# mLSTM and S5 hybrid layer on eight cores: gated branches transposed apart, S5 read-out moved inside a product, loads and start reordered

## Chip, cores and metric

One Trainium2 chip, eight cores, one program launched once on all eight with no exchange between them. The metric is the device time in microseconds of the slowest core. TensorE is called PE below, VectorE DVE, ScalarE ACT, GpSimd POOL, and SyncE's queue of transfers SP.

## The reference

One layer (DEPTH is 1, D is 1024) for a prompt of 512 tokens and 8 single-token samples:

```
h = RMSNorm(x);  q,k,v,o,ig,fg,u,gA,gB = h @ w_in + b_in
hA  = mLSTM(q,k,v,ig,fg), 4 heads of 256, per-head RMSNorm;   yA = (sigmoid(o)*hA) @ w_a
yS  = S5(u): complex diagonal scan, then gelu, then yS*sigmoid(yS @ w_glu);   yB = yS @ w_b
x   = x + (sigmoid(gA)*yA + sigmoid(gB)*yB) @ w_out
x   = x + (silu(hf @ w_ff1) * (hf @ w_ff3)) @ w_ff2,  hf = RMSNorm(x)
y   = RMSNorm(x);  also the new mLSTM and S5 states of prompt and samples
```

## The kernel before

Each core owns 64 prompt tokens and one sample: T = 65 rows. All shared weights arrive as 140 **units** of 128 x 1024 float32 (512 KB), numbered in the order in which PE uses them: u (4), q (8), k (8), output gate o (8), gate B (8), v (8), gate A (8), A = w_a (8, units 52 to 59), GLU (2, units 60 and 61), B = w_b (4, units 62 to 65), OUT = w_out (8, units 66 to 73), then 66 of the FFN (74 to 139) in chunks of 512 hidden columns. SP issues the loads in one list, in order, each into a ring slot. `load(n)` (L533) waits until the slot's earlier unit is used, or, for a slot laid over other data, until that data is dead. Slot AFTER_S5 lies over the output matrices of the S5 branch, so the first OUT unit (66) waits for `y_done`, and every load behind it in the list waits too. Slots AFTER_MERGE (first used by unit 88) wait for `mixt_done`; AFTER_MEMORY (unit 80) for `c_done`.

A unit is used in one of two ways (`product`, L1331 and L1333). **Whole**: one float32 matmul per 512 columns, which leaves two records in the trace. **Split**: ACT copies the unit to a rounded high part (`ahead`, L601), DVE subtracts to get the low part (L918), and PE does three matmuls per 512 columns. `WHOLE` and `is_split` say which. High parts live in 4 buffers, so ACT may not start one before the unit four splits back is used. ACT and DVE carry `ahead(k)` calls at hand-chosen places in their streams.

The order on each engine is written out by hand. PE: gate logits as x arrives, `project_u(0)` and (1) with the sums of squares, q, `project_u(2)`, (3) with small products, k absorbed into q head by head (`turn_g`), tables and states of the S5 scan, scores, o, gate B, v, gate A, the key and value parts of the memory update (last line L1599). Then it waits for `scan_pool` and reads the S5 outputs (L1608, which ends in `y_done`), does A (`dense`, with four outer products L1615 between its units 4 and 5), GLU, the memory product (L1646), B, four more outer products, the transposes of the merged branches (L1353), a few clock-keeping matmuls (L1365), OUT, and the FFN.

POOL runs the S5 scan (L472 to L476) as one long chain from the last state eviction to `scan_pool`.

The merge is on DVE: mA = A times its gate, then per half mB = B times its gate (L1246) and mA = mA + mB (L1247), each waiting for the one before; PE transposes mA; DVE copies it out (L1250). `take_outer` on DVE (L1231) evicts the outer products. At the end the last unit of w_ff2 finishes two banks of 512 columns; DVE adds, ACT squares with accumulation, a root, a reciprocal, scaling, store.

Of the kernel before, what the change touches and what calls it, by code (L numbers as in the profile page):

```python
# [26 lines left out]
P = 128  # L27
# [60 lines left out]
CHUNKS = -(-F_TILES * P // CHUNK)  # L88

# [22 lines left out]
def ffn_count(kind, c):  # L112
# [74 lines left out]
T_BANKS = (4, 5, 3)  # L187
# [22 lines left out]
def build(nc, wst, xt, xtok, col_p, row_p, b_v, bias_gates, g_fin, wg, wk_part, wv_part, bz, cz, c_own, c_part, x_own,  # L210
          y_o, cp_o, cs_o, ns_o, m_o, s5_o):
    ctx = ExitStack()
    with ctx:
# [109 lines left out]
        xcol = sb("norm_columns", [T, 3])  # L323
# [187 lines left out]
        def _(sp):  # L511
            def load(n):
# [28 lines left out]
            load(AT_U[0])  # L541
            sp.dma_start(cp[:, N_COL_FIRST:], col_p[:, N_COL_FIRST:]).then_inc(col_in, 16)
            sp.dma_start(rp[:], row_p).then_inc(col_in, 16)
            load(AT_U[1])
            sp.dma_start(BZ[:].rearrange("p c q n -> p (c q n)"), bz).then_inc(bz_in, 16)
            load(AT_Q)
            load(AT_Q + 1)
            for n in range(AT_Q + 2, N_KT + 2):
                load(n)
# [36 lines left out]
        def _(act):  # L586
# [89 lines left out]
            def take_gs(h):  # L676
# [4 lines left out]
                act.copy(GS[h % 2][:, 512:1024], ps[0:T, (5, 1)[h % 2], :]).then_inc(gs_act, 1)  # L681
# [73 lines left out]

            act.wait_ge(y_raw, 1)
# [47 lines left out]
            act.wait_ge(x2_ready, 1)  # L804
            af(xsq2[:, 0:512], x1[:, 0:512], ACT.Square, accum_out=xcol[:, 2:3]).then_inc(x2_sq, 1)
            act.wait_ge(x2_ready, 2)
            own.do(af(xsq2[:, 512:1024], x1[:, 512:1024], ACT.Square, accum_out=xcol[:, 1:2]))
            act.wait_ge(x2_half, 1)
            af(xcol[:, 1:2], xcol[:, 1:2], ACT.Sqrt, bias=xcol[:, 2:3], scale=1.0 / D).then_inc(roots, 1)
            act.wait_ge(s5_pool, 4)  # L810
# [6 lines left out]
        def _(pool):  # L817
# [81 lines left out]
            pool.wait_ge(x2_ready, 2)  # L899
            pool.wait_ge(xo_in, 32)  # L900
            tt(xr[:, 512:1024], x1[:, 512:1024], gf[:, 512:1024], ALU.mult).then_inc(s5_pool, 1)  # L901

        @block.vector
        def _(dve):
# [85 lines left out]
            def take_gs(h):  # L990
# [4 lines left out]
                dve.tensor_copy(GS[h % 2][:, 0:512], ps[0:T, (4, 0)[h % 2], :]).then_inc(gs_dve, 1)  # L995
# [82 lines left out]
            ahead(N_KT + 4)  # L1078
            dve.wait_ge(qbk_done, 1)
            dve.tensor_copy(qbk[:], ps[:, 1, 0:H * T]).then_inc(qbk_ready, 1)  # L1080
            take_u(3)
# [121 lines left out]

            dve.wait_ge(y_done, 1)
# [5 lines left out]
            ahead(N_GLU + 2)  # L1210
# [3 lines left out]
            for j in range(2):  # L1214
                cols = slice(512 * j, 512 * j + 512)
                own.add(tt(mA[:, cols], ps[0:T, j, :], gA[:, cols], ALU.mult))
# [23 lines left out]
            for j in range(2):  # L1240
# [5 lines left out]
                own.do(tt(mB[:, cols], ps[0:T, 3 + j, :], gB[:, cols], ALU.mult))  # L1246
                tt(mA[:, cols], mA[:, cols], mB[:, cols], ALU.add).then_inc(mixb_ready, 1)  # L1247
# [52 lines left out]
            for j in range(2):  # L1300
                cols = slice(512 * j, 512 * j + 512)
                dve.wait_ge(half_done, j + 3)
                tt(x1[:, cols], x1[:, cols], ps[0:T, 6 + j, :], ALU.add).then_inc(x2_ready, 1)  # L1303
            dve.wait_ge(x2_sq, 1)
            ts(xcol[:, 2:3], xcol[:, 2:3], 1.0 / D, EPS, ALU.mult, ALU.add).then_inc(x2_half, 1)
            dve.wait_ge(x2_ready, 2)
# [6 lines left out]
        def _(pe):  # L1313
# [57 lines left out]
            for k in range(KC):  # L1371
                pe.wait_ge(xg_ready, k + 1)
                for half in range(2):
                    tokens = slice(HALF * half, HALF * half + HALF)
                    mm(ps[64 * half:64 * half + 32, 2, 0:HALF], WG[:, k, 0:32], XG[:, k, tokens], start=k == 0, stop=k == KC - 1)
                    last = mm(ps[64 * half + 32:64 * half + 36, 2, 0:HALF], WG[:, k, 32:36], XG[:, k, tokens], start=k == 0, stop=k == KC - 1)
                keep_clock(7, {0: 3, 1: 7, 3: 2}.get(k, 0))
                if k == KC - 1:
                    last.then_inc(gates_done, 1)
# [28 lines left out]

            def project_u(c):
# [3 lines left out]
                for k in range(KC):  # L1413
                    if (c, k) == (0, 4):
# [3 lines left out]
                    mm(ps[:, 4 + c % 2, 0:U_HALF], w[:, P * k:P * k + P], XG[:, k, 0:U_HALF], start=k == 0, stop=k == KC - 1)  # L1418
                    last = mm(ps[:, 6 + c % 2, 0:PAST + T - U_HALF], w[:, P * k:P * k + P], XG[:, k, U_HALF:PAST + T], start=k == 0, stop=k == KC - 1)  # L1419
                last.then_inc(unit_used, 1)  # L1420

            project_u(0)
# [28 lines left out]
            for h in range(H):  # L1451
                if h == 1:
                    pe.wait_ge(qbk_ready, 1)
# [3 lines left out]
                for e in range(NE):  # L1457
                    w = unit()
                    if h == 0 and e == 0:
                        pe.wait_ge(q_ready, 2)  # L1460
                    if h == 0 and e == 1:
                        pe.wait_ge(low_ready, QUERIES_PARTS)
                    for j in range(2):
                        if (h, e, j) == (0, 0, 1):
                            pe.wait_ge(u_ready, CT)
                        last = product(ps[0:T, (4, 0)[h % 2] + j, :], rows(qT)(NE * h + e), w, slice(512 * j, 512 * j + 512), e == 0, e == NE - 1)
# [137 lines left out]
            pe.wait_ge(scan_pool, 1)  # L1604
            for q in range(PAIRS):
# [255 lines left out]
```

## Time and profile before

| | us |
|---|---|
| median of 3 runs (lowest, highest) | 364.2 (363.61, 365.39) |
| the profiled execution, its own time | 365.68 |
| its span on the slowest core (core 5) | 363.9 |
| spans of the eight cores | 358.7 to 363.9 |
| PE / DVE / ACT / POOL busy | 339.8 / 254.2 / 196.2 / 137.1 |
| HBM read over the span | 84.41 MB |

Times of rows count from the start of a core's span. A row's L number is a line of the kernel before; idle time before an instruction is put in brackets with what ended it; the granted clock of TensorE (PEclk) is a share of 2.4 GHz.

### The profile page before, as it was taken

How to read it: one execution, taken by the hardware profiler on the slowest of the kernel's cores; microseconds unless marked ns; L12 is line 12 of the kernel's file. 1: busy time of each engine (PE TensorE's matmuls, PEld its weight loads, DVE VectorE, ACT ScalarE, POOL GpSimd, SP SyncE). 2: the span in 40 equal slices, each digit the busy share in tenths (PEclk: the TensorE clock that was granted, in tenths of full speed). 3: DMA queues.
4: the chain of work that ended last, by engine and by line, in shares of the span. 5: the costliest groups of instructions: out<-in, count | busy, mean ns of one | idle time of the engine just before them, and what ended most of it. 6: DMA issues, size and time to landing. Idle time of an engine off the chain costs nothing.

```text
span 363.9 us, 4702 instructions; the slowest of 8 cores (358.7 to 363.9 us)
## 1 busy us (share of the span) xinstructions
PE 339.8 (93%) x1739; PEld 219.6 (60%) x1739; DVE 254.2 (70%) x347; ACT 196.2 (54%) x280; POOL 137.1 (38%) x187
## 2 busy tenths in 40 slices
PE   8599999879999999999999559999999999999993
PEld 6287477547788488456557535665545555555671
DVE  2739999576829968225745924378676989898983
ACT  2635683595572344313553303425287878787874
POOL 2578501000059999999989950000000000000001
PEclk9999999998999999999999959998999999999998
DMA  7963692296247694799999329999999999999601
GB/s 175 316 230 107 203 312 74 71 267 183 60 142 234 195 310 189 225 323 327 302 319 349 124 13 314 303 349 269 348 280 319 335 344 340 296 317 344 239 0 31
DMA packets 23187, 86.21 MB, mean 237 GB/s; under 512 B 2688, under 2 KB 2944, under 8 KB 22524
## 3 DMA queue, kind: packets, MB, share of 16 engines
q1 hardware_dynamic: 22654, 84.46, 73.9%
q0 software_dynamic: 288, 1.22, 1.0%
q8 instruction: 14, 0.23, 0.3%
q10 hardware_dynamic: 222, 0.23, 0.2%
q14 instruction: 9, 0.07, 0.1%
HBM read 84.41 MB, written 1.48 MB: 236 GB/s over the span
## 4 chain that ended last, share of the span: by engine, by line
PE 58%; POOL 29%; DMA 3%; DVE 3%; ACT 3%; issue 2%; SPq 0%; POOLq 0%; DVEq 0%; ACTq 0%
PE ps L1333 32%; PE ps L1331 8%; POOL tree_product L472 8%; POOL s_states L476 6%; POOL tree_product L475 6%; POOL tree_cross L473 5%; PE ps L1418 4%; PE ps L1419 4%; POOL tree_cross L474 4%; DMA x_features<-xt 2%; PE ps L1495 2%; PE ps L1615 1%; ACT u_by_step L637 1%; PE ps L1353 1%; PE ps L1480 1%
## 5 line engine op out<-in xcount | busy, mean ns | idle before, releaser
L918 DVE TENSOR_TENSOR w_low<-w,w_high 128x1024 fp32r<-128x1024 f32 x105 | 141.8, 1377 | 35.8 <-ACT w_high L601 34.8
L601 ACT CAST w_high<-w 128x1024 fp32r<-128x1024 f32 x105 | 107.9, 1047 | 60.7 <-PE ps L1333 40.9
L1333 PE MATMUL ps<-w_high,rows_high 128*65 128x512 f32 (+1 forms) x124 | 52.0, 419 | 2.1 <-DVE w_low L918 2.1
L1333 PE MATMUL ps<-w_low,rows_high 128*65 128x512 f32 (+1 forms) x124 | 47.7, 385 | 0.0
L1333 PE MATMUL ps<-w_high,rows_low 128*65 128x512 f32 (+1 forms) x124 | 47.5, 383 | 0.0
L472 POOL TENSOR_TENSOR tree_product<-s_states,abar_powers 128x896 f32<-128x896 f32 (+11 forms) x16 | 25.4, 1585 | 49.1 <-ACT s_states L708 47.9
L901 POOL TENSOR_TENSOR x_normed<-x,g_final 65x512 f32<-65x512 f32 x1 | 1.3, 1253 | 103.5 <-DVE x L1303 103.5
L1333 PEld LDWEIGHTS ps<-w_high,rows_high 128*65 128x65 f32 x124 | 17.3, 139 | 15.5 <-issue 6.2
L1333 PEld LDWEIGHTS ps<-w_low,rows_high 128*65 128x65 f32 x124 | 17.2, 138 | 12.0 <-issue 3.2
L1333 PEld LDWEIGHTS ps<-w_high,rows_low 128*65 128x65 f32 x124 | 17.1, 138 | 10.7 <-issue 0.8
L476 POOL TENSOR_TENSOR s_states<-s_states,tree_product 128x896 f32<-128x896 f32 (+11 forms) x16 | 23.0, 1438 | 1.3
L475 POOL TENSOR_TENSOR tree_product<-tree_product,tree_cross 128x896 f32<-128x896 f32 (+11 forms) x20 | 20.7, 1035 | 1.6
L1418 PE MATMUL ps<-x_gained,w 128*128 128x257 f32 x64 | 20.5, 402 | 0.0
L1331 PE MATMUL ps<-w,h_own 128*65 128x512 f32 x44 | 20.4, 594 | 0.0
L1333 PE MATMUL ps<-w_high,h_own_high 128*65 128x512 f32 x42 | 20.0, 475 | 0.0
L1419 PE MATMUL ps<-x_gained,w 128*128 128x256 f32 x64 | 19.6, 387 | 0.0
L637 ACT COPY u_by_step<-u_before 32x224 f32<-32x224 f32 x28 | 16.6, 593 | 2.4 <-DVE u_own L965 1.7
L1333 PE MATMUL ps<-w_high,hidden_high 128*65 128x512 f32 x44 | 17.4, 395 | 0.0
L1333 PE MATMUL ps<-w_high,hidden_low 128*65 128x512 f32 x44 | 17.3, 393 | 0.0
L1333 PE MATMUL ps<-w_low,hidden_high 128*65 128x512 f32 x44 | 17.3, 393 | 0.0
L1333 PE MATMUL ps<-w_low,h_own_high 128*65 128x512 f32 x42 | 16.5, 393 | 0.0
L1333 PE MATMUL ps<-w_high,h_own_low 128*65 128x512 f32 x42 | 16.5, 393 | 0.0
(361 smaller groups left out, 609.8 us busy)
## 6 DMA issues: line engine op xcount, KB each, us to landing
w<-wst SPq DMA_DIRECT2D x140, 512.0 KB, 11.3
x_tokens<-xtok SPq DMA_DIRECT2D x1, 2048.0 KB
x_features<-xt SPq DMA_DIRECT2D x3, 512.0 KB, 9.5
c_own_sample<-c_own SPq DMA_DIRECT2D x1, 1024.0 KB, 9.4
v_part_weights<-wv_part SPq DMA_DIRECT2D x1, 1024.0 KB, 12.3
c_part_samples<-c_part SPq DMA_DIRECT2D x1, 1024.0 KB, 10.9
out_cs<-c_part_samples POOLq DMA_DIRECT2D x1, 1024.0 KB, 9.9
q_absorbed_tokens<-bias_gates SPq DMA_DIRECT2D x2, 260.0 KB
```

Source lines behind the costliest of these rows:

```text
L472: own.add(tt(prod, frm, a_re, ALU.mult))
L473: own.add(tt(cross[:, 0], frm[:, 1], a_ni, ALU.mult))
L474: own.do(tt(cross[:, 1], frm[:, 0], a_im, ALU.mult))
L475: own.do(tt(prod, prod, cross, ALU.add))
L476: own.do(tt(to, to, prod, ALU.add))
L601: act.copy(WH[HIGH_IN[i]][:], W[SLOT[n]][:]).then_inc(hi_ready, 1)
L637: return act.copy(by_pair[32 * j:32 * j + 32, q, cs, 0:NB], uP[32 * q:32 * q + 32, cs, j:PAST:STEP])
L918: return tt(to, whole, high.bitcast(F32), ALU.subtract)
L1331: return mm(out, rows[2], w[:, cols], start=start, stop=stop)
L1333: last = mm(out, rows[r], w[part][:, cols], start=start and t == 0, stop=stop and t == 2)
L1418: mm(ps[:, 4 + c % 2, 0:U_HALF], w[:, P * k:P * k + P], XG[:, k, 0:U_HALF], start=k == 0, stop=k == KC - 1)
L1419: last = mm(ps[:, 6 + c % 2, 0:PAST + T - U_HALF], w[:, P * k:P * k + P], XG[:, k, U_HALF:PAST + T], start=k == 0, stop=k == KC - 1)
```

## The change

- **Start.** The first u unit is loaded after the second piece of x, the second after the last piece, four q units ahead of the S5 input matrices. PE does step k - 1 of `project_u(0)` right behind gate step k; the squares move into `project_u(1)`; fewer clock-keeping matmuls.
- **Banks.** The absorbed queries of heads 0 and 2 go to banks 0 and 1, those of 1 and 3 to banks 4 and 5; the wait for u(3) moves from head 0 to head 1; DVE's copy of q times b_k moves ahead of a low part; the tables use banks 0, 1, 3.
- **Splits.** Units 32 (gate B), 48 (gate A), 70 (OUT) and the two whole units of w_ff3's first chunk become split.
- **Within A.** The S5 read-out goes from ahead of A to behind A's unit k = 5; the outer products 0, 1 go behind k = 4 and 2, 3 behind k = 6. ACT and DVE make the high and low parts of the rest of A and of GLU ahead of their waits for the S5 outputs.
- **Merge.** DVE's two additions go. PE multiplies mA and mB each by the identity, 8 matmuls per branch, and the second group accumulates on the first in the bank. Outer products 4, 5 stand behind these and 6, 7 behind k = 2 of OUT. The clock-keeping pair ahead of OUT goes. SP's AFTER_MERGE loads also wait for the last outer product.
- **End.** The last chunk's two w_ff2 units are both awaited, then used by columns: 512, 256, 256, the last 256 in bank 2; the adds, squares and POOL's product follow these pieces.

```
+WHOLE -= {N_GB + 4, N_GA + 4, N_OUT + 4}
-        return kind == "w2" or i % 2 == 1 or c > 0
+        return kind != "w1" or i % 2 == 1 or c > 0
...
                 elif SLOT[n] == AFTER_MERGE:
                     sp.wait_ge(mixt_done, 2)
+                    sp.wait_ge(outer_done, NS // 2)
...
+                if i == 1:
+                    load(AT_U[0])
+            load(AT_U[1])
...
# ScalarE and VectorE, ahead of their waits for the S5 outputs
+            ahead(N_GLU + 2)
             act.wait_ge(y_raw, 1)
...
+            ahead(N_GLU + 2)
             dve.wait_ge(y_done, 1)
...
-                own.do(tt(mB[:, cols], ps[0:T, 3 + j, :], gB[:, cols], ALU.mult))
-                tt(mA[:, cols], mA[:, cols], mB[:, cols], ALU.add).then_inc(mixb_ready, 1)
+                tt(mB[:, cols], ps[0:T, 3 + j, :], gB[:, cols], ALU.mult).then_inc(mixb_ready, 1)
...
+            for k in range(KC):
+                pe.wait_ge(xg_ready, k + 1)
...
+                keep_clock(7, {0: 3, 1: 3}.get(k, 0))
+                if k == 1:
+                    w_first = unit()
+                if k:
+                    u_step(0, k - 1, w_first)
...
-            pe.wait_ge(scan_pool, 1)
-            for q in range(PAIRS):
+            def s5_outputs():
+                pe.wait_ge(scan_pool, 1)
+                for q in range(PAIRS):
...
+            def within_a(k):
+                if k in (4, 6):
                     pe.wait_ge(k8_ready, 2)
                     pe.wait_ge(at_ready, KC)
+                    outer(k - 4)
+                    outer(k - 3)
+                if k == 5:
+                    s5_outputs()
...
+            for part, src in enumerate((mA, mB)):
+                for j in range(2):
+                    pe.wait_ge(mixb_ready, 2 * part + j + 1)
+                    for m in range(4 * j, 4 * j + 4):
+                        last = mm(bank(j)[:, m % 4, :], src[:, P * m:P * m + P], ident[0:T, 0:T], start=part == 0 and m % 4 == 0,
+                                  stop=part == 1, skip_group_check=True)
+                    if part == 1:
+                        last.then_inc(mixt_done, 1)
+            for b in range(NS // 2, NS // 2 + 2):
                 outer(b)
...
-            keep_clock(5, 2)
             pe.wait_ge(mixw_ready, 2)
-            dense((4, 5), rows(mixT), parts=MIX_PARTS, halves=True)
+            def last_outers(k):
+                if k == 2:
+                    for b in range(NS // 2 + 2, NS):
+                        outer(b)
+            dense((4, 5), rows(mixT), parts=MIX_PARTS, halves=True, between=last_outers)
...
+                if kind == "w2" and c == CHUNKS - 1:
+                    last_units.append(w)
+                    if len(last_units) == chunk_tiles(c):
+                        for a, b in LAST_COLS:
```

## Rows read from the trace of the kernel before

**Rows 1.** Spans and mean granted clock of cores 2 and 5

```profile
core 2: 361.2 us, clock 0.980
core 5: 363.9 us, clock 0.968
```

**Rows 2.** Timeline around the S5 read-out: start us, us, engine, line, op, tiles, count

```profile
198.04 7.50 DVE L918 TENSOR_TENSOR w_low<-w,w_high 128x1024 fp32r<-128x1024 f32 x3
...
199.84 5.08 PE L1599 MATMUL ps<-k_weighted,x_tokens 128*128 128x128 f32 x44
...
204.41 2.01 POOL L473 TENSOR_TENSOR tree_cross<-s_states,minus_im_powers 128x496 f32<-128x496 f32 x1
...
206.39 1.02 POOL L474 TENSOR_TENSOR tree_cross<-s_states,abar_powers 128x496 f32<-128x496 f32 x1
...
213.25 1.99 PE L1608 MATMUL ps<-s_states,c_blocks 128*32 128x65 f32 x64 [8.33 <-POOL s_final L507]
...
215.16 3.26 PE L1331 MATMUL ps<-w,heads 128*65 128x512 f32 x4
215.32 2.71 SPq L533 DMA_DIRECT2D w<-wst  x4
```

**Rows 3.** Busy us by engine in three stretches of core 5, granted clock, DMA share, GB/s

```profile
205.00:216.00 11.00, 2.75 (x65) 2.03 (x66) 6.17 (x12) 2.38 (x5) 9.30 (x7) 0.62 0.18 53
...
216.00:346.00 130.00, 129.87 (x561) 74.63 (x560) 99.81 (x108) 84.03 (x94) 1.63 (x3) 0.98 0.97 308
...
258.00:345.00 87.00, 86.89 (x390) 50.65 (x389) 73.18 (x71) 65.29 (x70) 0.00 (x0) 1.00 0.98 319
```

**Rows 4.** Weight loads (L533) of core 5: the one issued at 215.3, then the last two

```profile
DMA to landing us min/median/max: 5.2/5.2/5.2
...
L533 SPq DMA_DIRECT2D w<-wst x2: 1698/1742/1787, 324.6 to 326.3; - x2
...
DMA to landing us min/median/max: 18.7/19.0/19.2
```

**Rows 5.** The same of core 2: its last three weight loads

```profile
L533 SPq DMA_DIRECT2D w<-wst x3: 1174/1619/2821, 323.7 to 326.6; - x3
...
DMA to landing us min/median/max: 20.0/20.1/20.5
```

**Rows 6.** The chain that ended last, in order of time: start us, us, what

```profile
222.58 1.72 PE ps L1331 x4
...
240.68 4.14 PE ps L1333 x18
244.82 1.92 PE ps L1615 x8
246.74 0.78 PE ps L1353 x8
247.52 0.50 PE ps L1365 x4
...
248.04 3.17 PE ps L1331 x4
251.21 4.56 PE ps L1333 x18
```

**Rows 7.** Groups of L918 on DVE: first from 104 to 213 us, then from 282 to 352

```profile
L918 DVE TENSOR_TENSOR w_low<-w,w_high 128x1024 fp32r<-128x1024 f32 x22 | 42.4, 1960 | 17.9 <-ACT w_high L601 17.7
...
L918 DVE TENSOR_TENSOR w_low<-w,w_high 128x1024 fp32r<-128x1024 f32 x50 | 60.3, 1224 | 5.9 <-ACT w_high L601 5.0
```

**Rows 8.** Timeline of single engines: a low part at the start, two in OUT, a high part, PE's last matmul

```profile
33.13 1.22 DVE L918 TENSOR_TENSOR w_low<-w,w_high 128x1024 fp32r<-128x1024 f32 x1
...
249.62 2.36 DVE L918 TENSOR_TENSOR w_low<-w,w_high 128x1024 fp32r<-128x1024 f32 x2 [0.18 <-ACT w_high L601]
...
353.44 1.05 ACT L601 CAST w_high<-w 128x1024 fp32r<-128x1024 f32 x1
...
357.53 0.40 PE L1333 MATMUL ps<-w_high,hidden_low 128*65 128x512 f32 x1
```

More of the change, by code:

```diff
@@ L186 @@
 N_COL_FIRST = COL["ident"][0]
-T_BANKS = (4, 5, 3)
+T_BANKS = (0, 1, 3)
 HALF = SLOTS // 2
@@ L803, in _ @@
             af(sqj[:, 0:1], eps[0:T], ACT.Sqrt)
[L804 to L807, printed above, removed]
+            for j, (a, b) in enumerate(LAST_COLS):
+                act.wait_ge(x2_ready, j + 1)
+                last = af(xsq2[:, a:b], x1[:, a:b], ACT.Square, accum_out=xcol[:, 3 - j:4 - j])
+                if j < 2:
+                    last.then_inc(x2_sq, 1)
+            own.do(last)
             act.wait_ge(x2_half, 1)
             af(xcol[:, 1:2], xcol[:, 1:2], ACT.Sqrt, bias=xcol[:, 2:3], scale=1.0 / D).then_inc(roots, 1)
-            act.wait_ge(s5_pool, 4)
+            act.wait_ge(s5_pool, 5)
             act.wait_ge(rstd_ready, 2)
@@ L1369, in _ @@
             pe.wait_ge(wg_in, 16)
[L1371 to L1379, printed above, removed]
             def squares():
@@ L1417, in project_u @@
                         small_step(k)
[L1418 to L1422, printed above, removed]
+                    u_step(c, k, w)
+            for k in range(KC):
+                pe.wait_ge(xg_ready, k + 1)
+                for half in range(2):
+                    tokens = slice(HALF * half, HALF * half + HALF)
+                    mm(ps[64 * half:64 * half + 32, 2, 0:HALF], WG[:, k, 0:32], XG[:, k, tokens], start=k == 0, stop=k == KC - 1)
+                    last = mm(ps[64 * half + 32:64 * half + 36, 2, 0:HALF], WG[:, k, 32:36], XG[:, k, tokens], start=k == 0, stop=k == KC - 1)
+                if k == KC - 1:
+                    last.then_inc(gates_done, 1)
+                keep_clock(7, {0: 3, 1: 3}.get(k, 0))
[3 more added lines that the diff above has]
+                    u_step(0, k - 1, w_first)
+            u_step(0, KC - 1, w_first)
             project_u(1)
@@ L1463, in _ @@
                     for j in range(2):
[L1464 to L1466 removed]
+                        last = product(ps[0:T, (0, 4)[h % 2] + j, :], rows(qT)(NE * h + e), w, slice(512 * j, 512 * j + 512), e == 0, e == NE - 1)
                     last.then_inc(unit_used, 1)
@@ L1602, in _ @@
                     last.then_inc(at_done, 1)
-            pe.wait_ge(scan_pool, 1)
-            for q in range(PAIRS):
-                c, r = q // 4, 32 * (q % 4)
-                for part in range(2):
-                    last = mm(ps[r:r + 32, 3, T * c:T * c + T], CZ[:, part, q, :], XS[:, part, q, NB:NX], start=part == 0, stop=part == 1)
-            last.then_inc(y_done, 1)
+            def s5_outputs():
+                pe.wait_ge(scan_pool, 1)
+                for q in range(PAIRS):
+                    c, r = q // 4, 32 * (q % 4)
+                    for part in range(2):
+                        last = mm(ps[r:r + 32, 3, T * c:T * c + T], CZ[:, part, q, :], XS[:, part, q, NB:NX], start=part == 0, stop=part == 1)
+                last.then_inc(y_done, 1)
             def outer(b):
@@ L1693, in _ @@
                 w = unit()
+                if kind == "w2" and c == CHUNKS - 1:
+                    last_units.append(w)
+                    if len(last_units) == chunk_tiles(c):
+                        for a, b in LAST_COLS:
+                            for t, part in enumerate(last_units):
+                                out = ps[0:T, 2, 0:b - a] if b == D else ps[0:T, 6 + a // 512, 0:b - a]
+                                last = product(out, (hidH[:, c % 2, t, :], hidL[:, c % 2, t, :]), part,
+                                               slice(a, b), b == D and t == 0, t == len(last_units) - 1)
+                            last.then_inc(half_done, 1)
+                    continue
                 if (kind, c, i) == ("w1", 0, 1):
@@ L1707, in _ @@
                         last = product(ps[0:T, 2 + 2 * (c % 2) + (kind == "w3"), 0:n], rows(hf)(k), w, slice(o, o + n), k == 0, k == KC - 1)
-                last.then_inc(half_done if (kind, c, i) == ffn_order()[-1] else unit_used, 1)
+                last.then_inc(unit_used, 1)
 def kernel(**inputs):
```

74 lines of the change are left out of this document (37 added, 37 removed).

## The prediction

> **What bounds the kernel now.** I read the spans of the cores first: core 5 is the slowest, and core 2, 2.7 us shorter, matters below [rows 1]. The profiled execution took 365.68 us, its span is 363.9, and the median of the runs is 364.2. My sum is made on the span, and the difference is taken off 364.2. In the timeline PE ends its last product ahead of the S5 read-out at 199.84 + 5.08 = 204.9, then stands 8.33 us until POOL's scan is over at 213.2, and reads the outputs until 215.2 [rows 2]. Over 205 to 216 the granted clock is 0.62, so part of it was at 1.2 GHz [rows 3]; the first whole unit of A then takes 3.26 us [rows 2], where one at 2.4 GHz takes 1.72 [rows 6]. SP stood too: its next load is issued at 215.32 [rows 2], since the list waits for `y_done`. So two things start again at 215. PE is busy 129.87 of the 130 us from 216 to 346. The transfers run beside it at a DMA share of 0.97 and 308 GB/s [rows 3]. The first of those 74 loads lands 5.2 us after 215.3, the last at 326.3 + 18.7 = 345.0 [rows 4], and PE's last matmul ends at 357.9 [rows 8]. Near the end a load needs 19 us from issue to landing: the queue is deep, so the transfers themselves are its limit, and it is only some 9 us ahead of PE (345.0 + 2.5 for the last unit's high and low part, against 357.9 - 1.4 where PE begins it). **This is the point on which the change hangs: it lets PE go on, but not the stream.**
>
> **The change part by part.** A split unit costs PE 4.14 / 3 = 1.38 us, a whole one 1.72 [rows 6]; each newly split one saves 0.34.
>
> *Start.* In the new order PE could be done with u(1) some 4 us earlier, but q's second unit needs a low part that DVE ends at 33.13 + 1.22 = 34.4, behind reciprocals and gate sums that hang on the squares [rows 8], and these come no earlier than before. So PE wins about 1 to 1.5 us, and gives some back at q's last split unit, which waits for DVE again. Against it, a 0.5 MB load now stands before 1.5 MB of x, about 1.6 us at 319 GB/s [rows 3]. I take -0.5, bounds -2.5 and +2.5. Banks and the moved wait are in this number.
>
> *Two splits ahead of A* (32, 48): -0.7 on PE. They put two more low parts beside the scan. PE ends L1599 at 204.9 - 1.2 = 203.7.
>
> *Within A.* PE does A's k = 0 to 5, two whole and four split: 2 x 1.72 + 4 x 1.38 = 9.0, and two outer products, half of the 1.92 us of four [rows 6]: 1.0. It reaches the read-out at 213.7. The scan: DVE's low part takes 1.96 us beside it and 1.22 without it [rows 7], and the two half products of one step on POOL take 2.01 and 1.02 us, where the first ran beside a low part [rows 2]. So the two slow each other. Bounds for one added low part on the scan are 0 and 1.2 us; with two from the splits and one or two moved up into its end, I take +2.0 in all. The scan is over at 213.2 - 0.5 + 2.0 = 214.7, and `y_done` comes at 216.7, **1.5 us later than before**. If the two did not slow each other, `y_done` would come at 213.7 + 2.0 = 215.7. The GPSIMD Engine Reference of the Trainium skill (section 1, Specifications) says that POOL's SBUF interfaces are shared with DVE and contend with DVE instructions that have two SBUF inputs, which a low part is. By that rule the trace agrees, with the 2.01 against 1.02.
>
> Then k = 6, 7, two outer products, and GLU (1.72 + 1.38): 216.7 + 2.8 + 1.0 + 3.1 = 223.6. Before, GLU ended at 234.0: B's start, 238.82, is 4.85 us of the memory product later, and three split units of B end at 240.68 + 4.14 = 244.82 [rows 6]. So PE is 10.4 us ahead. B's units landed long ago, and their high parts need only buffers. B ends at 234.4.
>
> *Merge.* Before, 244.82 to 248.04 = 3.2 us of outer products, transposes and clock-keeping [rows 6], with DVE's adds beside them. Now 16 identity matmuls of 65 columns: eight transposes take 0.78 us [rows 6], 0.1 each, and a 128-column float32 record 5.08 / 44 = 0.115 [rows 2], so two of half the width also 0.12. 16 x 0.12 = 1.9, bounds 1.6 and 3.7. With two outer products 2.9: -0.3. The adds' 1.4 us on DVE cost nothing before and save nothing.
>
> *OUT.* The products 6, 7 put +1.0 into it, the split of 70 takes 0.34. DVE's queue: low parts of 68, 69 (2.36 us [rows 8]), then the eviction of products that PE makes only behind k = 2, and behind that the low part of unit 70. It comes about 1.1 us late: +1.1, bounds 0 and 2. The first whole unit took 3.17 us and the three after it 4.56 in place of 4.14 [rows 6], clock at 1.2 GHz after small matmuls; the same kind still stands there, so I leave it. +1.8 in all. SP's new wait for the last outer product holds unit 88, and the 51 loads behind it in SP's list, until 237.3 + 1.7 + 2.8 + 1.0 = 242.8. The stream needs some 1.64 us a unit (0.524 MB at 319 GB/s [rows 3]) and comes to unit 88, its 23rd, near 216.7 + 5.2 + 22 x 1.64 = 258, so 15 us of cover.
>
> *FFN and end.* Two splits -0.7. The last chunk by columns: the last piece's add and square shrink, -0.2; but both units must be there first. PE ends its work, if never starved, 10.4 + 0.3 - 1.8 + 0.7 = 9.6 us earlier, and the span is 354.1.
>
> *The stream.* It restarts at 216.7. 40 MB at 308 GB/s took 129.7 us [rows 3, 4]. Loads that waited for units that PE had not used are now free, so I let it run at the 319 of the stretch with a full queue: 130 x 308 / 319 = 125.5, with 2 us to start 127.5, bounds 123 and 130. Last landing 344.2. Then a high part 1.05 and a low part 1.22 with two hops [rows 8], 2.5; both units of the last chunk, 2.8; and from PE's end to the span's, 363.9 - 357.9 = 6.0, less 0.2: 355.3. So on core 5 the stream bounds, by a little. Core 2's last load lands at 326.6 + 20.0 = 346.6 [rows 5], 1.6 later than core 5's. With +1.5 - 2.2 it is 345.9, and the same 11.1 us end at 357.0. **That core is then the slowest**: 363.9 - 357.0 = 6.9. The cores share what they read from, and some will do a little better: I take -7.5, and 364.2 - 7.5 = 356.7.
>
> The HBM Reference of the Trainium skill (Specifications) gives each of two streaming cores of a pair about 358 GB/s; no stretch here averages that, and the measured 319 goes into the sum. By that page 40 MB would take 112 us, and the time would be that of rival 2.
>
> **The rivals.**
> 1. *The stream gains nothing.* It keeps its 129.7 us and more as all cores now pull at once. Core 2 lands at 346.6 + 1.5 = 348.1 and ends at 359.2: 359.5. For it: DMA share already 0.97 over the whole stretch [rows 3].
> 2. *PE bounds.* The stream has room, and the clock stays up through OUT, which takes off 3.17 + 4.56 - 1.72 - 4.14 = 1.9: 354.1 - 1.9 = 352.2, so 352.5. For it: some cores start their stream earlier. Against: 319 GB/s with a full queue.
> 3. *The change doesn't do what it says.* PE reaches the read-out late or waits in A for its low parts, and the end stays within 1.8 us: 363.5. Against: DVE ends the three low parts that it makes for A ahead of the read-out at 198.04 + 7.50 = 205.5, and PE needs the last of them at 211 [rows 2].
> 4. *Slower.* The read-out now stands behind six units, and all 74 loads stand behind the read-out. Each us by which PE is late there (waits for DVE's masked keys or ACT's copies, a clock at 1.2 GHz through A, 10 us more) moves the whole stream. From the sum, span = `y_done` + 140.3 on the worst core; it is slower than before once `y_done` passes 223.6, and by over 0.5% from 225.4: 366.5. Against: nothing that A needs is late by more than 2 us.
>
> **How the numbers follow.** About 0.5% (1.8 us) is what a measurement here can tell from no change. Forecast 0.52, rival 1 0.20, rival 2 0.20, rival 3 0.04, rival 4 0.04. So faster 0.92, same 0.04, slower 0.04. The range takes in both rivals next to the forecast and the start's bounds: 352 to 361.
>
> **What would show it.** PE's 8.33 us wait at L1608 falls below 2, and its clock does not drop there. SP's list restarts between 215 and 218. B ends near 234. In OUT, PE waits about 1 us for the low part of unit 70. Near the end PE waits for low parts that wait for landings, and the last landing is near 344 to 346. If the last landing stands 5 us or more before its high part, rival 2 is right; if it is at 348 or later, rival 1; if the restart is later than 220, the sum is wrong at A.

## The result, and the profile after

The changed kernel is slower: 1.0129 times the kernel before, 95% interval 1.0095 to 1.0163. Its undisturbed executions took 368.8 and 369.9 us, the kernel before beside it a median of 364.4. I had forecast 356.7, with a range to 361 and a chance of 0.04 for slower. (In some executions of most kernels here a pair of cores or more shows a granted clock near 0.91 and takes some 20 us longer; these are left out here and below, and where few executions are left I give the spans of the cores at 0.945 or more.)

The profiled execution took 368.8 us; core 2 is the slowest, as forecast, but at 367.0 in place of 357.0. That it is core 2 is luck: in the other execution it took 362.5 us and core 4 was the slowest at 368.1.

```profile
core 2: 367.0 us, clock 0.975
```

Around the read-out, in the timeline of core 2 (start us, us, engine, line, op, tiles, count, idle before):

```profile
201.34 7.41 PE L1619 MATMUL ps<-k_weighted,x_tokens 128*128 128x128 f32 x64
...
213.03 6.73 DVE L927 TENSOR_TENSOR w_low<-w,w_high 128x1024 fp32r<-128x1024 f32 x3 [0.50 <-ACT w_high L605]
...
222.33 1.98 PE L1629 MATMUL ps<-s_states,c_blocks 128*32 128x65 f32 x64 [3.41 <-POOL s_final L509]
...
224.41 7.63 SPq L536 DMA_DIRECT2D w<-wst  x12
```

These answer to [rows 2]. The wait ahead of the read-out is 3.41 us, shorter but not under 2, and no clock drop stands before it (1.00 in the first row below, 0.62 in [rows 3]). But everything stands later: the three low parts moved up for A and GLU take 6.73 us beside POOL's scan, where three without it take 3.7 at 1.22 each [rows 8], PE's last product ahead of A ends at 201.34 + 7.41 = 208.75, and SP's list restarts at 224.41, not at 216.7. By my own rule "restart later than 220: the sum is wrong at A".

```profile
205.00:216.00 11.00, 11.00 (x60) 6.98 (x58) 10.34 (x11) 5.67 (x12) 10.69 (x7) 1.00 0.27 84
216.00:346.00 130.00, 125.64 (x606) 74.67 (x606) 100.28 (x110) 82.54 (x93) 9.11 (x8) 0.96 0.93 297
258.00:345.00 87.00, 86.04 (x386) 50.34 (x386) 78.06 (x75) 67.44 (x73) 1.04 (x2) 1.00 1.00 328
```

The columns are those of [rows 3]. The stream with a full queue moves 328 GB/s, 3% more than the 319 I took. Its last issues answer to [rows 4, 5]:

```profile
L536 SPq DMA_DIRECT2D w<-wst x4: 1050/1850/1903, 329.5 to 334.4; - x4
...
DMA to landing us min/median/max: 17.1/18.0/18.4
```

The last landing is at 334.4 + 17.1 = 351.5, so 127.1 us behind the restart. In the kernel before the same core restarted its list at 214.20, and its last load landed at 346.6, 132.4 us behind that:

```profile
214.20 115.20 SPq L533 DMA_DIRECT2D w<-wst  x74
```

By my 11.1 us behind it, core 2 would have ended at 362.6. It ended at 367.0, and the loads do not set that end: the high parts of the last two units start at 354.87, over 3 us behind the last landing, and from the read-out to the end PE waits 1.9 us in all, 0.85 in OUT and 1.01 ahead of the last two units, both times for a low part on DVE. What sets it is PE's own chain (core 2, start us, us, what):

```profile
239.97 2.99 PE ps L1346 x13
242.97 3.86 PE ps L1680 x32
246.82 2.00 PE ps L1636 x4
248.82 3.60 PE ps L1344 x4
252.43 3.00 PE ps L1346 x12
255.43 1.07 PE ps L1636 x4
...
256.53 0.87 DVE c_part_samples L1240 x2
...
257.67 1.15 DVE w_low L927
...
258.86 5.11 PE ps L1346 x21
```

B ends at 242.97, forecast 234.4. The 16 identity products (L1680) take 3.86 us, two outer products (L1636) 2.00, then the first unit of OUT 3.60 and two outer products in OUT 1.07. From 256.50 to 258.86 the chain runs over DVE, which evicts them and makes the low part of unit 70. That stretch is not PE's wait: PE uses unit 69 until 258.02 and stands 0.85 us (core 2, timeline of PE):

```profile
257.63 0.39 PE L1346 MATMUL ps<-w_high,rows_low 128*65 128x512 f32 x1
258.86 0.45 PE L1346 MATMUL ps<-w_high,rows_high 128*65 128x512 f32 x1 [0.85 <-DVE w_low L927]
```

From B's end to OUT's end it is 263.97 - 242.97 = 21.0 us. The same core in the kernel before:

```profile
239.79 4.14 PE ps L1333 x18
243.93 1.92 PE ps L1615 x8
245.85 0.78 PE ps L1353 x8
246.63 0.50 PE ps L1365 x4
...
247.15 1.93 PE ps L1331 x4
...
254.96 3.46 PE ps L1333 x15
```

There it is 258.42 - 243.93 = 14.5. So of the 5.8 us by which core 2 is longer than before (361.2 [rows 1]), B's end gives back 1.0, merge and OUT cost 6.5, and 0.3 falls behind OUT. Half of the 6.5 is the clock. Taken from B's last record to the clock-keeping matmuls behind OUT, core 2 goes from 15.1 to 21.7 us; core 4, whose granted clock stays at 1.00 there in both kernels, goes from 15.1 to 18.4. On core 5, at 1.2 GHz in the first unit of OUT in both kernels (3.17 and 3.67 us), it is 16.7 and 21.7.

The late read-out begins at the start. In the kernel before, then in the changed one (both core 2):

```profile
22.07 0.60 DVE L947 RECIPROCAL rstd_all<-rstd_all 128x72 f32<-128x72 f32 x1 [4.25 <-ACT rstd_all L622]
...
31.25 1.22 DVE L918 TENSOR_TENSOR w_low<-w,w_high 128x1024 fp32r<-128x1024 f32 x1
...
102.75 1.73 POOL L472 TENSOR_TENSOR tree_product<-s_states,abar_powers 128x896 f32<-128x896 f32 x1 [48.56 <-ACT s_states L708]
...
211.48 0.59 POOL L507 COPY s_final<-s_states 128x64 f32<-128x64 f32 x1
```

```profile
28.02 0.60 DVE L956 RECIPROCAL rstd_all<-rstd_all 128x72 f32<-128x72 f32 x1 [7.98 <-ACT rstd_all L626]
...
37.20 1.22 DVE L927 TENSOR_TENSOR w_low<-w,w_high 128x1024 fp32r<-128x1024 f32 x1
...
108.29 1.73 POOL L474 TENSOR_TENSOR tree_product<-s_states,abar_powers 128x896 f32<-128x896 f32 x1 [51.85 <-ACT s_states L712]
...
222.03 0.25 POOL L509 COPY s_final<-s_states 128x64 f32<-128x64 f32 x1
```

The reciprocal, which waits for PE's sums of squares, comes 5.95 us later, the first low part too, and the scan begins 5.5 us later. The scan then takes 222.28 - 108.29 = 114.0 us in place of 212.07 - 102.75 = 109.3. So the read-out is 10.2 us late in all, where I had 1.5. Core 2 is the hard case: in the mean of the eight cores the reciprocal comes at 26.3 in place of 22.0, the scan begins at 105.4 in place of 101.9 and takes 113.6 in place of 109.3, and SP's list restarts at 220.6 in place of 213.3.

### The profile page after: what moved, and what is told of

Read it like the earlier page. It is cut to its first block, busy times and chain, and to the rows that moved or that the text cites. A ratio compares the mean times of both kernels' runs of the same rounds, so it can differ in the third digit from the quotient of the medians.

```text
span 367.0 us, 4769 instructions; the slowest of 8 cores (360.4 to 367.0 us)
## 1 busy us (share of the span) xinstructions
PE 342.5 (93%) x1763; PEld 222.3 (61%) x1763; DVE 260.8 (71%) x352; ACT 200.9 (55%) x287; POOL 139.6 (38%) x188
## 3 DMA queue, kind: packets, MB, share of 16 engines
q0 software_dynamic: 288, 1.22, 0.8%
## 4 chain that ended last, share of the span: by engine, by line
PE 46%; POOL 30%; DVE 7%; ACT 3%; issue 2%; DMA 1%; POOLq 0%; ACTq 0%; DVEq 0%
PE ps L1346 29%; POOL s_states L478 7%; POOL tree_product L474 7%; POOL tree_product L477 7%; POOL tree_cross L475 4%; POOL tree_cross L476 4%; PE ps L1344 3%; PE ps L1515 2%; PE ps L1414 2%; DVE w_low L927 2%; PE ps L1415 2%; PE ps L1636 1%; PE ps L1680 1%; DMA w<-wst 1%; PE ps L1500 1%
## 5 line engine op out<-in xcount | busy, mean ns | idle before, releaser
L927 DVE TENSOR_TENSOR w_low<-w,w_high 128x1024 fp32r<-128x1024 f32 x110 | 149.7, 1391 | 31.8 <-ACT w_high L605 30.7
L605 ACT CAST w_high<-w 128x1024 fp32r<-128x1024 f32 x110 | 112.7, 1046 | 58.4 <-PE ps L1346 40.8
L1346 PE MATMUL ps<-w_low,rows_high 128*65 128x512 f32 (+1 forms) x130 | 50.1, 386 | 0.0
L474 POOL TENSOR_TENSOR tree_product<-s_states,abar_powers 128x896 f32<-128x896 f32 (+11 forms) x16 | 22.8, 1427 | 53.0 <-ACT s_states L712 51.9
L1346 PEld LDWEIGHTS ps<-w_high,rows_high 128*65 128x65 f32 x130 | 18.1, 139 | 17.1 <-issue 5.7
L478 POOL TENSOR_TENSOR s_states<-s_states,tree_product 128x896 f32<-128x896 f32 (+11 forms) x16 | 26.4, 1651 | 1.3
L477 POOL TENSOR_TENSOR tree_product<-tree_product,tree_cross 128x896 f32<-128x896 f32 (+11 forms) x20 | 23.7, 1183 | 1.6
L641 ACT COPY u_by_step<-u_before 32x224 f32<-32x224 f32 x28 | 16.5, 588 | 4.7 <-DVE u_own L974 4.0
L1346 PE MATMUL ps<-w_high,hidden_high 128*65 128x512 f32 (+1 forms) x46 | 17.6, 383 | 1.0 <-DVE w_low L927 1.0
L1346 PE MATMUL ps<-w_low,hidden_high 128*65 128x512 f32 (+1 forms) x46 | 17.6, 383 | 0.0
L1346 PE MATMUL ps<-w_high,hidden_low 128*65 128x512 f32 (+1 forms) x46 | 17.6, 383 | 0.0
L1344 PE MATMUL ps<-w,h_own 128*65 128x512 f32 x36 | 16.7, 595 | 0.0
## 6 DMA issues: line engine op xcount, KB each, us to landing
x_features<-xt SPq DMA_DIRECT2D x3, 512.0 KB, 11.1
c_part_samples<-c_part SPq DMA_DIRECT2D x1, 1024.0 KB, 11.1
```

Source lines behind the costliest of these rows:

```text
L474: own.add(tt(prod, frm, a_re, ALU.mult))
L477: own.do(tt(prod, prod, cross, ALU.add))
L478: own.do(tt(to, to, prod, ALU.add))
L605: act.copy(WH[HIGH_IN[i]][:], W[SLOT[n]][:]).then_inc(hi_ready, 1)
L641: return act.copy(by_pair[32 * j:32 * j + 32, q, cs, 0:NB], uP[32 * q:32 * q + 32, cs, j:PAST:STEP])
L927: return tt(to, whole, high.bitcast(F32), ALU.subtract)
```

## The experiments

**First four: undo one part each, and one part alone.** Theory 1: the read-out, and with it the list of loads, is late, through the start and the low parts beside the scan. Theory 2: the merge and OUT cost it.

*Start undone.* The load order, gate steps, u(0), squares and clock-keeping of before, the rest as changed:

```
-                if i == 1:
-                    load(AT_U[0])
-                    if (c, k) == (1, 1):
+                    if (c, k) == (0, 4):
                         squares()
...
```

> The changed kernel with the load order and PE's first products of the kernel before; the rest of the change stays. Theory 1 (the read-out is late, and the start is part of why): the scan starts 2 to 4 us earlier, y_done on the slowest core comes at 220 to 222 in place of 224.4, and the time falls by 2 to 4 us against the changed kernel, to about 1.005 times the time before. Theory 2 (the merge and OUT cost it alone): the time falls by less than 1 us, since the loads were already 1.9 us ahead of PE on that core. Theory 3 (the transfers are slower beside eight cores of new order): unchanged within 0.5 us.

Measured: 0.9961 (0.9942 to 0.9981), some 6 us under the changed kernel, more than forecast. The restart on the eight cores is at 214.4 to 218.0. The scan begins at 101.1 in the mean of its cores, as before the change. Theory 1 holds for its first part: the start alone carries more than the whole loss.

*Merge undone.*

```
+                own.do(tt(mB[:, cols], ps[0:T, 3 + j, :], gB[:, cols], ALU.mult))
+                tt(mA[:, cols], mA[:, cols], mB[:, cols], ALU.add).then_inc(mixb_ready, 1)
...
+            for b in range(NS // 2, NS):
                 outer(b)
```

> The changed kernel with the merge of the kernel before: DVE adds the branches, PE transposes once, all four outer products stand ahead of it, the clock-keeping pair is back, and SP does not wait for the last outer product. Theory 2 (merge and OUT cost the time): from B's end to OUT's end 16 to 17 us in place of 21.7, so PE is 5 us ahead of where it was, and the time falls until the loads bound it, by 2 to 4 us. Theory 1 (only the late read-out, through the loads): the loads restart at the same y_done, so the time falls by less than 1 us, and PE's gain turns up as waits for low parts near the end.

Measured: 0.9994 (0.9970 to 1.0017), 4.9 us under. On core 3 of its profile (361.7 us) the same chain reads:

```profile
242.79 1.92 PE ps L1636 x8
244.71 0.77 PE ps L1366 x8
245.48 0.50 PE ps L1378 x4
...
246.00 3.58 PE ps L1344 x4
249.58 9.03 PE ps L1346 x39
```

258.61 - 242.79 = 15.8 us from B's end to OUT's end. Theory 2 holds too. The two prices together are more than the loss, because something else gains: the next run but one.

*Splits undone* (`WHOLE` and `is_split` of before).

> The changed kernel with units 32, 48, 70 and the two of w_ff3 whole again. Theory 1: two low parts fewer beside the scan, the scan is 1 to 2 us shorter, PE takes 0.7 us more ahead of A; y_done comes 1 us earlier on the slowest core and the time falls by 0 to 1 us. Theory 2 (the low part of unit 70 comes late in OUT): PE's wait of 2.4 us in OUT goes, 0.34 us is paid for it, and 0.7 in the FFN: the time falls by 1 to 2 us.

Measured: 1.0062 (1.0030 to 1.0094), 2.4 us under, a little more than either theory had; its interval and that of the changed kernel just part. The restart on core 2 comes at 222.0 and its OUT has no wait. (The 2.4 us of the expectation are the stretch over DVE; PE's own wait was the 0.85 us.) The scan takes 112.7 to 112.8 us on its eight cores, against 113.0 to 114.7 in the changed kernel: the low parts of units 32 and 48 cost it some 0.9 us together.

*The move within A alone*, on the kernel before:

```
+            ahead(N_GLU + 2)
             act.wait_ge(y_raw, 1)
...
+            ahead(N_GLU + 2)
             dve.wait_ge(y_done, 1)
...
+                if k == 5:
+                    s5_outputs()
```

> The kernel before with one part of the change: the read-out behind A's unit k = 5, outer products behind 4 and 6, and the high and low parts of A and GLU ahead of the waits for the S5 outputs. Theory 1: without the late start and the splits the scan ends within 1.5 us of the kernel before, y_done at 215 to 217.5 on the slowest core, GLU ends 6 to 9 us earlier than before, and the end is set by the loads: 0.98 to 0.99 times the time before. Rival (the loads gain nothing from it, since they wait for y_done): the last landing moves with y_done and the time is 0.995 to 1.005 times the time before.

Measured: 0.9790 (0.9764 to 0.9816), 356.9 us. **This one part gives what I had forecast for the whole**; that the two numbers meet is luck, since the forecast had the other parts in it. The rival falls: on the slowest core the restart moves by only 0.9 us (216.21 on core 6, 215.32 before; 1.6 in the mean of the eight), the last issue is at 326.6, and that load lands 17.4 to 18.7 us later, at 344.0 to 345.3: where it landed before (345.0), 127.8 to 129.1 us behind the restart. The core ends 9 us earlier all the same. The move brings PE up to the loads and not the loads forward, as I had it. In its timeline stands the row that I had not looked for:

```profile
208.12 2.75 POOL L476 TENSOR_TENSOR s_states<-s_states,tree_product 128x992 f32<-128x992 f32 x1
...
210.93 4.00 POOL L507 COPY s_final<-s_states 128x64 f32<-128x64 f32 x1
211.34 3.48 DVE L919 TENSOR_TENSOR w_low<-w,w_high 128x1024 fp32r<-128x1024 f32 x3
```

A copy of 64 elements that takes 0.25 us elsewhere ends 0.1 us behind three low parts, 3.75 us late. From the scan's first row (102.03 on this core) to the copy's end it is 112.9 us, against 109.3 before. By all eight cores it is 112.5 to 113.0 against 109.1 to 109.5. Three low parts of 1.16 us each came into that stretch, and 3.5 us is what they take: their whole length goes onto the scan. It does so also on core 5, where the copy takes 0.25. The Trainium skill (SBUF — State Buffer, section "SBUF: two separate sides") says that GpSimd and a VectorE instruction with two SBUF inputs share a port pair, and that whichever comes first holds it for its whole instruction while the other stands. By that page's rule the row agrees in that one of the two stands; here the copy, whose row begins 0.4 us ahead of the first low part, stands through all three.

**Second four.** Here I read profiles and core spans, as told above. The mean core span is 360.0 for the kernel before in this job, 362.2 for the changed kernel in its own, and 352.8 for the move within A alone.

*Freed loads.* The move within A, and the S5 slots join later, so that units 66 to 70 need not wait for `y_done`:

```
-         (N_A, range(AFTER_VALUES, AFTER_OWN)), (N_A + 11, range(AFTER_OWN, AFTER_MEMORY)),
+         (N_A, range(AFTER_VALUES, AFTER_OWN)), (N_A + 11, range(AFTER_OWN, AFTER_S5)), (N_OUT + 5, range(AFTER_S5, AFTER_MEMORY)),
```

> The kernel with only the move within A (the fourth run), and the four slots that are laid over S5 data join the ring at unit 71 in place of 63: units 66 to 70 go into slots that A's units free from 206 us on, and only unit 71 waits for y_done. Theory 1 (the list of loads that waits for y_done bounds that kernel): five loads of some 1.6 us each pass ahead of y_done, the last landing comes 5 to 8 us earlier, PE's waits for low parts near the end (some 3.5 us between B's end and the last matmul) go, and the time falls by 2.5 to 3.5 us, to 0.970 to 0.973. Rival (the transfers are slower by what they gain, or ScalarE and VectorE bound the end): less than 1 us, 0.977 or more.

Measured: mean span 351.8, one whole undisturbed execution at 356.65. The loads passed the point some 9 us earlier, and it gave 1 us. Theory 1 in its strong form (only the loads bound) falls for this kernel; loads and PE stood level.

*Merge on the clean base* (the edit of the merge put onto the move within A).

> The kernel with only the move within A, and the change's merge: identity products of both branches, two outer products behind them and two in OUT, SP's wait for the last. Theory 2: the merge costs by itself. B's end to OUT's end goes from 16.7 to some 20 to 21.7 us; the loads had no slack there, so about 2 to 4 us of it reach the end: 0.985 to 0.990. If its cost in the whole change hung on the late start alone, it is within 1 us of the fourth run.

Measured: mean span 355.1, 2.3 over the base. Two stretches of core 0, then of core 6, of the same execution (columns as in [rows 3]):

```profile
235.00:239.00 4.00, 4.00 (x15) 1.99 (x15) 2.71 (x4) 3.19 (x4) 0.00 (x0) 1.00 0.89 205
239.00:243.00 4.00, 4.00 (x18) 2.23 (x17) 2.46 (x6) 2.39 (x3) 0.00 (x0) 1.00 1.05 304
```

```profile
235.00:239.00 4.00, 4.00 (x15) 2.33 (x15) 2.46 (x4) 2.50 (x4) 0.00 (x0) 0.66 0.99 271
239.00:243.00 4.00, 4.00 (x8) 1.56 (x7) 2.24 (x4) 0.96 (x2) 0.00 (x0) 0.50 0.99 313
```

Core 0 keeps 2.4 GHz through OUT and takes 17.7 us from B's end to OUT's end; core 6 falls to 1.2 GHz behind the identity products, its first unit of OUT takes 3.68 us, and it takes 20.9. The base takes 16.5 to 16.8 on its eight cores, with a slow first unit (3.1 to 3.6 us) on all of them. What stood ahead was the same on cores 0 and 6, 32 records of 65 columns.

*Squares early*, in the changed kernel:

```
-                    if (c, k) == (1, 1):
-                        squares()
...
                 if k:
                     u_step(0, k - 1, w_first)
+                if k == 5:
+                    squares()
```

> The changed kernel with one thing moved back: PE sums the squares behind step 5 of the first u unit, not behind the first step of the second. Theory 1a (the start is late because the squares stand behind 11 more u steps, and root, reciprocal, gate logits and the first low parts all hang on them): the root at 28 us comes at 22 to 23, q's last unit ends at 46 to 48 in place of 52 to 54 on the slowest core, and the time falls by 4 to 6 us against the changed kernel, to about 0.997 to 1.002. Theory 1b (the start is late because a weight load stands before the last pieces of x): the root comes 2 us earlier at most and the time falls by less than 2 us.

Measured: on its six undisturbed cores the reciprocal comes at 20.0 to 23.0, in the changed kernel at 25.0 to 28.0. The latest is on core 4 (356.2 us):

```profile
22.98 0.60 DVE L956 RECIPROCAL rstd_all<-rstd_all 128x72 f32<-128x72 f32 x1 [3.83 <-ACT rstd_all L626]
```

The mean span is 359.9, 2.3 under the changed kernel's, about half of what theory 1a had for the slowest core. With the whole start undone the mean is 358.1. The scan begins at 102.9 in the mean of those six cores, at 105.4 in the changed kernel and at 101.1 with the whole start undone. So the squares' place is some half of the start's cost. The rest lies with the load order or u(0) between the gates, and no run parts these two.

*Outer products ahead of OUT*, in the changed kernel (`range(NS // 2, NS)` behind the identity products, none in OUT).

> The changed kernel with outer products 6 and 7 ahead of OUT, beside 4 and 5, in place of behind OUT's third unit. Theory 2a (the outer products in OUT and the late low part of unit 70 cost the time): the 2.4 us wait for that low part falls to less than 1, B's end to OUT's end goes from 21.7 to 19 or 19.5, and the time falls by 1.5 to 2 us, if the loads allow. Theory 2b (the identity products themselves and the clock behind them cost it): those 2.4 us come back as a wait elsewhere or in the first units of OUT, and the time falls by less than 0.8 us.

Measured: mean span 362.0 against 362.2; its two whole undisturbed executions took 370.6 and 372.4. Theory 2a falls. No wait is left in OUT on core 5, and the time is the same. The 2.4 us of both theories were 0.85 us of PE's wait on every core, so less was at stake than I wrote:

```profile
240.39 3.93 PE ps L1680 x32
244.32 3.71 PE ps L1636 x8
248.02 3.61 PE ps L1344 x4
251.63 9.96 PE ps L1346 x39
```

The eight records of outer products, 1.92 us in [rows 6], take 3.71 here, at a granted clock of 0.50 over 244 to 248, where the four and four of the changed kernel's core 2 took 2.00 + 1.07. What the wait gave back went to the clock.

**Third four**, meant to time these and a best version; again by core spans.

*The move within A, freed loads, the change's tail, and w_ff3's splits:*

> The kernel with the move within A, the four S5 slots joining the ring at unit 71, the change's tail by columns, and the two whole w_ff3 units split. The sixth profile showed that freeing the loads lands the last unit 8 us earlier but moves PE's end by less than 1 us, so from B on PE is the bound. Then the tail (0.2 to 0.8 us) and the two splits (0.7 us) reach the end: 0.2 to 1 us for the freed loads and these two give 355.0 to 356.0 us, 0.974 to 0.977 of the time before. If the move within A was bounded by the loads after all: 0.970 or less.

*The same without the freed loads:*

> The same without the freed loads. If loads and PE stand level in the fourth run, the loads take back most of the 0.7 us of the two splits: 0.2 to 0.8 us slower than the run with freed loads. If PE alone bounds: equal within 0.2 us.

Measured, mean spans: 352.3 and 354.5, against 352.8 for the move alone. So tail and w_ff3 splits add nothing with freed loads and some 1.7 us without. The 2.2 us between the two runs are more than either expectation had, and few cores stand behind them (14 and 34).

*Squares early, and merge on the clean base, again:*

> The same kernel as n3_squares_early, for its time, since that job's runs were disturbed; its profile on undisturbed cores had the root 4 us earlier than the changed kernel, y_done at 216.9 to 219.9 in place of 218.2 to 224.4, and PE's end at 349.9 to 354.8 in place of 354.5 to 361.2. Theory 1a (the squares' place is the start's cost): 4 to 6 us under the changed kernel, 0.997 to 1.002 of the time before. Theory 1b (the load order): more than 1.006.

> The same kernel as n2_within_and_merge, for its time. Its profile had B's end to OUT's end at 17.7 us on two undisturbed cores and 20.9 on two others, against 16.7 in the fourth run; on the second pair the granted clock fell to 0.50 behind the identity products. Theory 2 (the merge costs by itself, about 1 us where the clock holds, 4 where it falls): the slowest core has the fall, 2 to 3.5 us over the fourth run, 0.984 to 0.989. Rival (its cost hangs on the late start): 0.982 or less.

Measured, mean spans: 359.2 and 355.2, as in the job before. For the whole kernels' times this job says nothing.

**Fourth four**, timed as whole kernels.

> The same kernel as n1_free_loads, for its time. Spans of its undisturbed cores were 350 to 354 us against 351 to 355 in the fourth run. PE bounds (my theory now): 0.5 to 1.2 us under the fourth run, 0.975 to 0.978. Loads bound: 0.972 or less.

Measured: 0.9763 (0.9741 to 0.9785), 356.2 us, the lowest ratio of the study, though its interval overlaps with that of the move alone. On its slowest core the last issues are at 320.8 where the base's are at 326.6 (profiles of the freed loads, then of the move alone):

```profile
L533 SPq DMA_DIRECT2D w<-wst x4: 1195/1440/2857, 314.9 to 320.8; - x4
```

```profile
L533 SPq DMA_DIRECT2D w<-wst x8: 1050/1368/2765, 315.5 to 326.6; - x8
```

Issues 6 us earlier end in some 1 us of time, and behind the read-out PE waits nowhere on any of the eight cores: PE bounds.

*Squares early and merge undone together:*

> The changed kernel with two things undone: the squares stand behind step 5 of u(0), and the merge with its outer products is that of the kernel before. If these two carry the loss and their prices add (some 4 and 5 us of the changed kernel's 368.7): 358.5 to 361, 0.985 to 0.992. The rest up to the 0.979 of the move alone is then the splits' low parts beside the scan and the tail. If the load order costs as much as the squares: 0.993 or more.

Measured: 0.9965 (0.9946 to 0.9985), outside what I expected. The restart comes at 216.9 to 220.4, 4.0 us behind that of the move alone in the mean (213.8 to 216.2). The traces divide it: the scan begins at 103.5 in place of 100.8, which is the rest of the start, and takes 113.8 in place of 112.8, which is the two splits beside it. Near the end PE waits for low parts on every core, 1.0 us of it ahead of the last two units.

*The tail on the move within A:*

> The kernel with the move within A and the change's tail. If the tail costs where the loads are just in time (the last unit but one is no longer used while the last one comes; both wait for the last low part): 1 to 2 us over the fourth run, 0.981 to 0.985. If the tail gains its 0.2 us as I forecast and the two splits of w_ff3 were what moved the second run of the last job: 0.977 to 0.979.

Measured: 0.9893 (0.9871 to 0.9916). At the end of core 6:

```profile
347.50 2.36 DVE L924 TENSOR_TENSOR w_low<-w,w_high 128x1024 fp32r<-128x1024 f32 x2 [0.44 <-ACT w_high L602]
...
350.01 0.41 PE L1344 MATMUL ps<-w_high,hidden_high 128*65 128x512 f32 x1 [1.03 <-DVE w_low L924]
```

PE begins both last units only when the second low part is there. This wait of 1.0 us stands on all eight cores of the changed kernel too.

*Merge on the clean base, third time:*

> The same kernel as n2_within_and_merge and p4_within_and_merge, for its time. Their undisturbed cores had a mean span of 355.1 and 355.2 us against 352.8 in the fourth run. The merge costs by itself: 2 to 3.5 us over the fourth run, 0.984 to 0.989. Its cost hangs on the late start: 0.982 or less.

Measured: 0.9856 (0.9834 to 0.9878), 359.7 us. Theory 2 holds: the base gave 0.979 in one job and 0.982 in another, so the merge costs 1.3 to 2.4 us by itself, and 2.0 to 2.3 by the mean spans of its first two runs. The base was not timed in this job.

**Last two**, to put tail and base on one chip.

> The same kernel as m4_within_alone. 0.978 to 0.984: it is bounded by loads and PE at once, so where the loads take 129 us in place of 127 it loses up to 1.5 us.

> The same kernel as q3_within_tail. If the tail's price is that both last units begin only when the last low part is there: 1.4 us of a split unit less 0.3 us at the end, so 0.8 to 1.8 us over r1_within_again. If it had no price and the job made the difference: within 0.5 us. If it is the whole 3.7 us: 3 or more.

Measured: 0.9820 (0.9786 to 0.9855) and 0.9832 (0.9797 to 0.9866); mean core spans 353.2 and 353.3. On one chip no price of the tail is resolved, and the same kernel gave 0.9893 in one job and 0.9832 in another. So the last job but one's 1% is not shown to be the tail's. What it costs stays open between nothing and 1%.

## Why the prediction was wrong, point by point

- **What bounds the kernel**: right on the wait. The stand ahead of the read-out and SP's list were the two things that started again there; moving the read-out alone gave 0.979. That the stream sets the new end, "by a little", is not borne out: with the move alone loads and PE stood level, and in the changed kernel PE was behind the loads.
- **Start, -0.5, bounds 2.5 either way**: this step failed first. I wrote that the sums of squares "come no earlier than before" and took them to come no later either. They came 6 us later on core 2 and 4.2 in the mean, since the edit puts them behind all of u(0) and the first step of u(1), and root, reciprocal, gates and the first low part all hang on them. The scan began 5.5 us late on core 2, more than twice my bound, and 3.5 in the mean. I had counted PE's order and not followed who waits for the moved instruction. The squares are some half of it; the other half is in the rest of the start and stays open.
- **The scan, +2.0**: mis-sized, and miscounted. I had three or four low parts more beside it; five came in. It measured +4.7 on core 2 and +4.3 in the mean. The three moved up cost 3.5, their full length, the two of the splits 0.9. For the three my upper bound of 1.2 each was the value to take.
- **`y_done` at 216.7**: 224.4 on core 2, from these two. The rule of rival 4, 140.3 us behind it on the worst core, gives 364.7.
- **The stream**: shorter than I had it. The 127.5 us are core 5's, and the 357.0 rests on core 2, whose list had restarted at 214.20 before and whose last load landed 132.4 us behind that. I added 1.5 and took off 2.2 there, so 130.2; it measured 127.1. The 140.3 of rival 4 mixes the two cores in the same way: core 5's `y_done` and core 2's end.
- **GLU 10.4 us ahead, B at 234.4**: on core 2, B ended 1.0 us ahead, in the mean of the cores 4.3. The head start was there in the move alone (B's end at 231.7 to 234.2 on its cores, 10.1 ahead in the mean), and the late scan took it.
- **Merge, -0.3**: mis-sized. An identity product leaves two records, and I priced a record of 65 columns as one of half of 128. 32 records took 3.5 to 4.1 us, at my upper bound of 3.7 or a little over. With the two outer products it is 5.86 on core 2 in place of 3.2: +2.7. Where the clock stays at 1.00 through both, it is 4.7: +1.4.
- **OUT, +1.8**: on core 2 15.2 us against 11.3, +3.9; on core 5, from whose rows I had the sum, +2.7. The outer products took the 1.0, and the wait for unit 70's low part was 0.85 us, where I had 1.1. The term that failed is the clock, "so I leave it": the first unit was already a matter of cores, 1.93 us on core 2 before and 3.60 after, and the fall now begins ahead of OUT. It takes seven of eight cores in the changed kernel's profile, three in the one before.
- **End, -0.2**: not resolved; no run shows a gain. The wait for both units, which I named and did not price, is 1.0 us on every core.
- **The rivals.** Rival 4 named the place and the rule: restart past 223.6 on the worst core. I gave it 0.04, since I looked for PE late "within A" and not for a scan late from its start. Its rule gives a span of 364.7 for the measured restart, near the 367.0, but it moves the whole stream, and on core 2 the stream had over 3 us to spare; that it comes so near is in part luck. Rival 1 did not occur in the changed kernel, whose loads took 127.1 us on core 2; with the move alone they came near its 129.7 (127.8 to 129.1). Rival 2 had the right engine, since PE bounds the changed kernel and the one with freed loads, but not its time: its condition, a clock that stays up through OUT, held on one core of eight.

## What to carry over

When an instruction is moved to fill an engine's gap, follow the chain of whoever waits for its result: here six microseconds of TensorE order came back as a scan that began 5.5 us late. An added VectorE instruction beside a long chain on GpSimd can cost the chain its whole length: three moved beside its end cost 1.15 us each, two put in further ahead some 0.5 each. So count them all, and take the upper bound. The chain that ended last shows what PE depended on, and not how long it stood: read the wait from PE's own rows. And a bundle of edits hides its good one: one of them alone gave 2%, and the others cost 3%.

## What was not expected of the hardware

- A 64-element copy on POOL took 4.00 us in place of 0.25, ending with three low parts on DVE. On core 5 of the same run, where the low parts came earlier, the copy took 0.25 and the scan as a whole the same 112.9 us.
- In one execution, behind the same 32 records of 65 columns, one core kept 2.4 GHz and another fell to 1.2 GHz: 17.7 against 20.9 us from B's end to OUT's end. In the changed kernel's profile it is 18.4 on one core and 20.1 to 21.7 on the other seven. What decides between the two is not shown.
- Behind 258 us the transfers moved 328 GB/s on the changed kernel's core 2, above the 319 that I had taken for a full queue [rows 3]. On core 2 it had been 321, and over all cores it went from 305 to 321 up to 317 to 328; their lists had restarted 7.3 us later in the mean. Why the rate rose is not shown.
